# A streamed weight ring: one bound on the bytes under way to the end, and the last wide units in column chunks

### Which function is being tuned?

```python
mix = jnp.concatenate([u, y], axis=-1) @ w_out[l]
x = x + rmsnorm(mix, norm_mix_post[l])
h = rmsnorm(x, norm_ffn_pre[l])
f = (jax.nn.silu(h @ w_gate[l]) * (h @ w_up[l])) @ w_down[l]   # w_down: 5632 x 2048
x = x + rmsnorm(f, norm_ffn_post[l])
```

### What was edited?

The list of smaller bounds for the last five transfers goes, and 8 MB is the bound to the end. The last five of the ten 4 MB units of `w_down` are brought by four transfers of one chunk each: all 128 partitions, a quarter of the row (8 KB). For these five TensorE waits for the first two transfers ahead of the unit's first half, and for the other two ahead of its second half.

```diff
+CHUNK_UNITS = 5
 UNDER_WAY = 8 * MB
-TAIL_UNDER_WAY = [2 * MB, 5 * MB // 2, 3 * MB, 4 * MB, 5 * MB]
...
-                transfers.append((n, slice(q, P, QUARTERS) if wide else slice(0, P), *parts[-1]))
+                by_chunks = AT_DOWN + DOWN_FULL - CHUNK_UNITS <= n < AT_DOWN + DOWN_FULL
+                rows, cols = slice(0, P), slice(0, size)
+                if by_chunks:
+                    cols = slice(q * size // QUARTERS, (q + 1) * size // QUARTERS)
+                elif wide:
+                    rows = slice(q, P, QUARTERS)
+                transfers.append((n, rows, cols, *parts[-1]))
...
-            n, rows, _, _ = transfers[t]
-            return len(range(P)[rows]) * stream[n][1]
+            _, rows, cols, _, _ = transfers[t]
+            return len(range(P)[rows]) * (cols.stop - cols.start)
...
-            left = len(transfers) - 1 - t
-            under_way = TAIL_UNDER_WAY[left] if left < len(TAIL_UNDER_WAY) else UNDER_WAY
-            return min(m for m in range(t) if sum(words(i) for i in range(m + 1, t + 1)) <= under_way)
+            return min(m for m in range(t) if sum(words(i) for i in range(m + 1, t + 1)) <= UNDER_WAY)
...
-                sp.dma_start(ring[rows, at:at + size], src[rows, :]).then_inc(signal, 16)
+                sp.dma_start(ring[rows, at + cols.start:at + cols.stop], src[rows, cols]).then_inc(signal, 16)
...
-                if q == 0:
-                    for signal, landed in parts:
-                        pe.wait_ge(signal, landed)
+                half = QUARTERS // 2
+                if AT_DOWN + DOWN_FULL - CHUNK_UNITS <= n < AT_DOWN + DOWN_FULL:
+                    needed = parts[half * q:half * (q + 1)]
+                else:
+                    needed = [] if q else parts
+                for signal, landed in needed:
+                    pe.wait_ge(signal, landed)
```

More of the change, by code:

```diff
@@ L332, in _ @@
             sp.dma_start(dt_cols[:, :, :], w_dt).then_inc(dtw_loaded, 16)
-            for t, (n, rows, signal, landed) in enumerate(transfers):
-                src, size = stream[n]
+            for t, (n, rows, cols, signal, landed) in enumerate(transfers):
+                src, _ = stream[n]
                 at = unit_slots[n][0] % SLOTS * STEP
                 if t >= FLIGHT:
-                    _, _, earlier, earlier_landed = transfers[must_have_landed(t)]
+                    _, _, _, earlier, earlier_landed = transfers[must_have_landed(t)]
                     sp.wait_ge(earlier, earlier_landed)
```

### Where does the old version spend its time?

The page is one execution under the profiler, slowest core; times in us unless marked ns, Lnnn a source line. Parts: engine busy times, 40 slices in busy tenths (PEclk is TensorE's granted clock), DMA queues, the critical chain, the costliest instruction groups (busy, mean ns, idle before and its releaser), DMA issues.

```text
span 598.7 us, 5935 instructions; the slowest of 8 cores (595.4 to 598.7 us)
## 1 busy us (share of the span) xinstructions
PE 365.4 (61%) x2577; PEld 182.9 (31%) x2577; DVE 65.4 (11%) x124; ACT 53.6 (9%) x108; POOL 6.0 (1%) x26
## 2 busy tenths in 40 slices
PE   3999999999955444643355434556546433554346
PEld 3758558587521111110111001111111212232123
DVE  2241011477300100000000000000000000000001
ACT  3242011221410100000000000000000100000000
POOL 3000000000000000000000000000000000000000
PEclk9999999999986767677767876776676687667767
DMA  8999999999999999999999999999999999999975
GB/s 268 332 342 342 339 340 338 346 349 342 343 345 342 345 342 342 350 343 339 348 332 352 342 340 342 339 343 348 345 339 351 347 338 344 345 337 341 347 272 160
DMA packets 11649, 200.25 MB, mean 334 GB/s; under 512 B 2916, under 2 KB 3172, under 8 KB 3560
## 3 DMA queue, kind: packets, MB, share of 16 engines
q1 hardware_dynamic: 11472, 199.63, 97.6%
q10 hardware_dynamic: 152, 0.24, 0.1%
HBM read 199.60 MB, written 0.26 MB: 334 GB/s over the span
## 4 chain that ended last, share of the span: by engine, by line
DMA 98%; SPq 0%; issue 0%; PE 0%; DVE 0%; ACT 0%; DVEq 0%
DMA ring<-in_w_ffn 44%; DMA ring<-in_w_down 20%; DMA ring<-in_w_glu 13%; DMA ring<-in_w_out 8%; DMA ring<-in_w_z 3%; DMA ring<-in_w_c 3%; DMA ring<-in_w_blocks 3%; DMA ring<-in_w_last 2%; DMA ring<-in_w_end 1%; SPq L341 0%; SPq L331 0%; DVE h_row L767 0%; PE ps L959 0%; ACT sq_work L507 0%; SPq L332 0%
## 5 line engine op out<-in xcount | busy, mean ns | idle before, releaser
L1028 PE MATMUL ps<-ring,h_t 128*32 128x512 f32 (+1 forms) x768 | 129.6, 842 | 133.0 <-DMA ring<-in_w_ffn 133.0
L1028 PEld LDWEIGHTS ps<-ring,h_t 128*32 128x32 f32 x768 | 35.0, 156 | 225.1 <-issue 225.1
L959 PE MATMUL ps<-ring,hid_t 128*32 128x256 f32 x704 | 62.0, 525 | 67.8 <-DMA ring<-in_w_down 66.9
L849 PE MATMUL ps<-x_t,ring 128*128 128x256 f32 x384 | 84.6, 380 | 0.0
L849 PEld LDWEIGHTS ps<-x_t,ring 128*128 128x128 f32 x384 | 72.6, 190 | 12.6 <-issue 2.9
L959 PEld LDWEIGHTS ps<-ring,hid_t 128*32 128x32 f32 x704 | 31.5, 149 | 98.1 <-issue 91.4
L756 DVE TENSOR_TENSOR hidden<-ps,silu_gate 128x512 f32<-128x512 f32 (+1 forms) x3 | 1.9, 647 | 262.0 <-PE ps L1028 262.0
L827 PE MATMUL ps<-ring,x_t 128*64 128x512 f32 x128 | 28.3, 595 | 0.0
L535 ACT ACTIVATE silu_gate<-ps 128x512 f32<-128x512 f32 (+1 forms) x3 | 1.7, 562 | 238.0 <-PE ps L1028 238.0
L959 PE MATMUL ps<-ring,y_t 128*32 128x512 f32 x64 | 12.2, 929 | 11.7 <-DMA ring<-in_w_out 11.7
L639 DVE SCALAR_TENSOR_TENSOR xs_t<-x_pad,par,xs_t 128x256 f32<-128x256 f32 x24 | 11.6, 484 | 45.8 <-ACT x_pad L438 45.2
(11 more groups left out here) (157 smaller groups left out, 139.5 us busy)
## 6 DMA issues: line engine op xcount, KB each, us to landing
ring<-in_w_ffn SPq DMA_DIRECT2D x64, 1024.0 KB, 24.5
ring<-in_w_down SPq DMA_DIRECT2D x40, 1024.0 KB, 24.5
ring<-in_w_ffn SPq DMA_DIRECT2D x32, 768.0 KB, 22.9
ring<-in_w_glu SPq DMA_DIRECT2D x8, 2048.0 KB, 19.3
ring<-in_w_out SPq DMA_DIRECT2D x16, 1024.0 KB, 24.1
ring<-in_w_blocks SPq DMA_DIRECT2D x6, 2048.0 KB, 18.7
ring<-in_w_z SPq DMA_DIRECT2D x4, 2048.0 KB, 19.0
ring<-in_w_c SPq DMA_DIRECT2D x2, 2048.0 KB, 18.3
```

Of the source, the lines that this page charges most:

```text
L849: last = pe.matmul(ps[:, block_bank(m), 0:WIN], w[:, b, k, :], x_t[:, k, :], start=(k == 0), stop=(k == KC - 1))
L959: last = pe.matmul(tile(bank, j)[:, 0:width], chunk, w[:, i, j, b, :], start=(first and i == 0), stop=(final and i == len(chunks) - 1))
L1028: last = pe.matmul(tile(pass_banks(i)[g], j)[:, 0:width], h_t[:, k, :], w[:, g, j, :], start=(k == 0), stop=(k == KC - 1))
```

### How fast was the old version?

| | |
|---|---|
| time, median of 3 runs | 601.29 us (599.32 to 601.86) |
| profiled execution, span of the slowest core (core 7) | 598.7 us |
| spans of the 8 cores in it | 595.4 to 598.7 us |
| TensorE matmuls busy | 365.4 us (61%) |
| DMA queue of the weights | 199.63 MB, 11472 packets, 97.6% of 16 engines' span |
| transfer of 1 MB of `w_down`, issue to landing (median) | 24.5 us |
| all traffic, mean over the span | 334 GB/s |
| chain that ended last | DMA 98% |

### What was predicted before the run?

Weight traffic was taken as the bound. Bounds (0.5 us won to 1 lost), earlier TensorE start (at most 0.3 won) and smaller pieces (0 to 1 lost) summed to near zero: 600.9 us, range 598.0 to 603.3 us.

### Did it help?

The edit hardly moved the run time (+0.3%).

The kernel after takes 602.17 us (median of 16 runs, 601.09 to 603.55) and the kernel before, beside it, 600.73 us (16 runs, 599.32 to 601.86). The ratio is 1.003 with a 95% interval of 1.0022 to 1.0038: about 1.8 us slower (0.003 x 601); the two medians by themselves are 1.4 us apart. The profiled execution of the kernel after has a span of 600.4 us on its slowest core, where that of before had 598.7.

What follows compares the result with a forecast made beforehand.

Steps and rivals of the forecast that it cites:

- What bounds the kernel: From the first wide weights to 570 us, weight traffic is the bound: DMA engines fully busy at about 344 GB/s a core.
- the 2.3 million bytes not moved in the tail: Up to 593.3 us, some 2.3 million bytes fewer than at 344 GB/s, 6.7 us of work; most would not be won.
- More under way lets the others finish sooner, not the slowest: At the stream's end, dropping the smaller bounds helps only engines that ran ahead: 0.5 us won to 1 us lost.
- the full pace to the end: In the last transfers, landings keep 352 then 354 GB/s until 593.33 us in spite of the smaller bounds.
- My way to a slower time: Smaller pieces cost 3% of the pace over 61 us and the ends lose their evening-out: 3 us, 604.3 us.
- TensorE is off the path; the chunks are worth 0.3 us at most: In the last 4 MB unit, TensorE starts half some 6 us earlier but ends 1.4 us before the last weights land.
- The smaller pieces, 0 to 1 us: The 20 chunk transfers have 128 pieces of 8 KB, not 32 of 32 KB: an estimated 0 to 1 us cost.
- Between 1 us won and 2 us lost: Whole kernel: the sum of the terms for bounds, earlier TensorE start and smaller pieces, called near zero.

### Why the prediction of no change, leaning to faster, was wrong

**The main cause.** The kernel became slower by 0.3% (ratio 1.003, 1.0022 to 1.0038; 1.0022, 1.001 to 1.0034, on another chip), and the largest part of that is that the smaller bounds on the last five transfers are gone. With them alone taken away it was slower by 0.13% (1.0004 to 1.0022) and, in a first measurement, 0.11% (0.9999 to 1.0023): some 0.7 us. The mean span of the eight cores, which scatters less, says the same: 0.86 and 0.72 us longer without the bounds, 0.40 us with the column chunks alone, 1.43 us with the whole change (each within 0.3 to 0.4 us). So by the mean spans the bounds are about half of the loss, the chunks and their waits about a quarter, and what is left is within the noise.

The stream ends with ten 4 MB units, three chunks of 1 MB and two halves, and its end waits for the slowest of the sixteen DMA engines. From the last landing of the tenth unit to the last of the stream that engine took 10.5 to 11.1 us in the four kernels that kept the bounds and 11.3 to 11.7 us in the five runs without. While the bounds hold the engines that have run ahead, those at work move faster: an 8 KB piece of the single chunks took 365 ns in the mean with the bounds and 380 and 384 ns without. That the idle engines give the slowest one their share of a common limit fits this. It isn't shown by itself: the records of the pieces don't name their engine, and the last 4 KB pieces were the faster ones without the bounds (173 and 176 ns against 207).

**What bounds the kernel: right.** I said that weight traffic sets the pace. The mean engine took the ten 4 MB units in 122.56 us before and 122.68 after.

**That the 2.3 million bytes not moved in the tail (6.7 us of work) would not come back: right.** The DMA share between 580 and 590 us rose from 0.72 to 0.95, the mean engine was done 1.3 us sooner, and the kernel was slower.

**The step that failed: "More under way lets the others finish sooner, not the slowest. I put this at 0.5 us won to 1 us lost."** That step holds the smaller bounds to be without worth for the end. The others did finish sooner. But the slowest engine's pace was taken for a constant, and it finished later; so the term was centred near zero. It cost 0.7 us in time, near the slow end of what I gave it; 0.3 to 0.6 us of it is seen in that engine's last stretch. I had compared 23.86 us for the last eight megabytes in flight (352 GB/s) with 17.76 us for the six behind them (354 GB/s) and read "the full pace to the end". That mean hid what I was looking for. The last two, from 588.09 us to 593.33, took 5.24 us: 2.1 million bytes at 400 GB/s. In the kernel before the slowest engine needed 11.02 us for the last 4 MB, which is 381 GB/s for the core at that engine's pace, against the 344 of the stretch ahead; with the bounds alone gone it was 11.34 and 11.61 us, or 370 and 361 GB/s. My way to a slower time did name the lost evening-out of the engines' ends, with 1.2 us (3 us less 3% of 61 us), and the main sum gave it no weight of its own.

**"TensorE is off the path; the chunks are worth 0.3 us at most": wrong in sign, if anything.** With the whole change in place 32 matmuls ran without a pause from the landing of the third single chunk to the last one on the slowest core, mostly at 1.2 GHz (mean granted clock 0.55 over them); before, TensorE waited for the last landing and had its 8 matmuls left, at 2.4 GHz. From the last landing to the second sum of squares the mean went from 0.75 to 1.04 us: on five cores of eight it was over 1.1 us, before on none. Kernels with chunks and halved waits had 3, 3, 3 and 5 cores at the low clock in some of their last eight matmuls, those without chunks 0, 0, 1 and 2. With the waits by halves undone it was 2 and the time the same as the whole change (1.0021), so the halved waits aren't shown to be the reason. The later start of the sum of squares is worth 0.1 to 0.3 us in the mean of the cores in the kernels with 8 KB chunks, and 0 to 0.1 us in those with the bounds alone changed. That the chunks win up to 0.3 us by an earlier start wasn't seen.

**"The smaller pieces, 0 to 1 us": in range, its cause not settled.** Five units in chunks gave 1.0005 (0.9995 to 1.0015), with the mean span 0.40 us longer (0.13 to 0.67), ten units 1.0017 (1.0004 to 1.0029). Both have the halved waits and cores at the low clock too, and the mean engine took 61.16 and 61.27 us for the last five units in chunks against 61.03 to 61.12 without, on chips of like speed: that is 0.1 to 0.2 us for 8 KB pieces. At 4 KB the kernel took 1.0105 times as long, but there the issuing queue was held up too, so that the number can't be carried over to 8 KB.

**The sum: the forecast didn't follow from it.** The terms were 0.5 us won to 1 us lost for the bounds, up to 0.3 us won for the earlier start of TensorE, and 0 to 1 us lost for the pieces. "Between 1 us won and 2 us lost" holds the loss of 1.8 us, and its middle is 0.5 us lost, or 601.8 us from the 601.29 that were known. The forecast of 600.9 us stood 0.4 us on the other side, with no reason given; that it came within 1.3 us of the measured 602.17 us is luck. The ratios of the bounds (0.0012) and the chunks (0.0005) add to 1.0017, which the second measurement of the whole change holds and the first doesn't (1.0022 at the least). Whether something is left that only both together cost stays open.

### What carries over to other kernels?

Where a stream ends on a transfer spread over many DMA engines, read its last part, not the mean busy share: idle engines near the end can be what makes the slowest one faster, and filling them can lengthen the kernel. Look at the pace of the last few transfers by themselves, as a mean over a long stretch hides it. A window of 10 us at 0.72 is not 2.8 us to be won. Here the bounds had to be tight: 5 to 2 MB paid, and 6.5 to 5 MB left the engines as far apart as no bounds. Where a change moves the slowest core by 0.1%, the mean span of all cores over many executions tells more than the median of the slowest.

### What did the runs show of the hardware?

- The sixteen engines of a core run up to 11 us apart in the stream, with all of them busy. The sixteen parts of one 1 MB transfer of the last five 4 MB units landed over 4.25 to 9.97 us in the kernel before and over 5.17 to 11.24 us in the kernel after, depending on the core. The distance grew slowly, from 6.5 us in the first unit to 7.6 us in the tenth (means of the kernel before).
- Bounds of 5 to 2 MB on the last five transfers brought that to 1.9 us at the last one; bounds of 6.5 to 5 MB left 6.5 us, and the mean core span 0.65 us above the kernel before, as without bounds.
- With some engines held back or done, the pieces of the others took less time: 365 ns against 380 and 384 for 8 KB, and 173 and 176 ns against 207 for 4 KB.
- With 4 KB pieces and up to 8 MB under way an issue of 256 pieces took 2.84 us (median; up to 7.1 us), where one of 32 pieces of 32 KB took 0.47 us and one of 128 pieces of 8 KB 0.33 us. The first issues of 256 pieces took 0.54 us: it began only when some were outstanding.
